# Seven products of a feed-forward half: a new order, three added in PSUM, three with both feature parts in one 512-column matmul, and a new order in the second head of the first mixer

## The edit

A wide matmul takes hi and lo features side by side (512 columns) against the hi weights and writes them to the two halves of a bank; a 256-column one then adds lo weights by hi features to the upper half. The products A11 B11, S2 T2 and A12 B21 are made so, and the second half of a round swaps banks 0 and 1. The last three products start onto the sums that lie in banks 0, 3 and 2. The adds on VectorE follow the new order, ScalarE copies one more half bank per half, and places of the other work in the lists move. The hi and lo tiles become one tensor each (h, t).

```diff
+def three_wide(k, out, wh, wl, xx, first, last, onto):
+    k.nc.tensor.matmul(out.rearrange("p (a n) -> p a n", a=2), wh, xx, start=first, stop=False, skip_group_check=onto)
+    return k.nc.tensor.matmul(out[:, HALF[1]], wl, xx[:, 0, :], start=False, stop=last, skip_group_check=onto)
...
-PRODUCTS = (("A11", "B11", 0), ("S2", "T2", 1), ("S1", "T1", 2), ("S3", "T3", 3),
-            ("A12", "B21", 1), ("S4", "B22", 2), ("A22", "T4", 3))
+PRODUCTS = (("A11", "B11", 0), ("S2", "T2", 1), ("S3", "T3", 3), ("S1", "T1", 2),
+            ("A12", "B21", 0), ("A22", "T4", 3), ("S4", "B22", 2))
+def seven_bank(k, s, b):
+    return k.bank[b ^ s if b < 2 else b][:, 0:256 if b > 1 else T]
...
         if x < 4:
-            event = ("f_p1", "f_c11", "f_c12", "f_c21")[x]
+            event = ("f_u", "f_c11", "f_c21", "f_c12")[x]
             pe.wait_ge(*(k.at(event, prior) if prior else k.at("f_h", (stage, r - 1, 1))))
         else:
-            pe.wait_ge(*k.at(("f_u", "f_e", "f_g")[x - 4], (stage, r, s)))
+            pe.wait_ge(*k.at(("f_p1", "f_u3", "f_c22")[x - 4], (stage, r, s)))
...
-            ins = three(k, k.bank[bank][:, 0:256], wh[:, w], wl[:, w], xh[:, kk, :], xl[:, kk, :],
-                        kk == 0, kk == 3)
+            if bank < 2:
+                ins = three_wide(k, seven_bank(k, s, bank), wh[:, w], wl[:, w], xx[:, :, kk, :],
+                                 x < 4 and kk == 0, kk == 3, x >= 4)
+                continue
+            ins = three(k, seven_bank(k, s, bank), wh[:, w], wl[:, w], xh[:, kk, :], xl[:, kk, :],
+                        x < 4 and kk == 0, kk == 3, x >= 4)
...
 def vector_mid(k, stage, r, s, x):
...
-        ve.tensor_tensor(u, p1, k.bank[1][:, 0:256], ADD).then_inc(*k.up("f_u", key))
+        ve.tensor_tensor(both, k.f_h[:, s, :], seven_bank(k, s, 1), ADD).then_inc(*k.dve.up())
+        ve.wait_ge(*k.dve.at())
+        ve.tensor_tensor(u, u, c22, ADD).then_inc(*k.up("f_u", key))
...
-        ve.tensor_tensor(e, u, k.bank[2][:, 0:256], ADD).then_inc(*k.up("f_e", key))
+        ve.tensor_tensor(c22, u, seven_bank(k, s, 3), ADD).then_inc(*k.up("f_u3", key))
...
-        ve.tensor_tensor(c22, e, k.bank[3][:, 0:256], ADD)
-        ve.tensor_tensor(u, u, k.bank[3][:, 0:256], ADD).then_inc(*k.up("f_g", key))
+        ve.tensor_tensor(c22, c22, seven_bank(k, s, 2), ADD).then_inc(*k.up("f_c22", key))
...
 def vector_c11(k, stage, r, s):
+    ve.wait_ge(*k.at("f_p1", key + ("C11",)))
+    x = k.f_h[:, s, HALF[0]]
+    ve.tensor_tensor(x, x, b[:, HALF[1]], ADD).then_inc(*k.up("f_c11", key))
+def vector_c21(k, stage, r, s):
+    ve.wait_ge(*k.at("f_p", key + (5,)))
+    ve.tensor_tensor(c21, u, seven_bank(k, s, 3), ADD).then_inc(*k.up("f_c21", key))
+    ve.wait_ge(*k.at("f_c21", key))
+    ve.wait_ge(*k.at("f_x1", key))
+    ve.scalar_tensor_tensor(x, x, -0.5, c21, MULT, MULT).then_inc(*k.dve.up())
 def vector_c12(k, stage, r, s):
+    ve.wait_ge(*k.at("used", AT[stage, "ab"[s], r]))
+    ve.wait_ge(*k.dve.at())
+    ve.tensor_tensor(k.f_h[:, s, HALF[1]], u, seven_bank(k, s, 2), ADD).then_inc(*k.up("f_c12", key))
...
 def scalar_first(k, stage, r, s):
-    sc.activation(k.f_h[:, s, HALF[0]], k.bank[0][:, 0:256], ACT.Copy).then_inc(*k.up("f_p1", (stage, r, s)))
+    sc.activation(k.f_h[:, s, :], seven_bank(k, s, 0), ACT.Copy).then_inc(*k.up("f_p1", (stage, r, s)))
 def scalar_products(k, stage, r, s):
+    sc.wait_ge(*k.at("f_u", key))
+    sc.wait_ge(*k.at("f_p", key + (4,)))
+    sc.activation(k.f_h[:, s, HALF[0]], seven_bank(k, s, 0)[:, HALF[0]], ACT.Copy
+                  ).then_inc(*k.up("f_p1", key + ("C11",)))
...
 # scalar_ffn, third round (r = 2)
             scalar_unit_a22(k, n)
+            scalar_unit_s(k, n)
             scalar_products(k, stage, r, 1)
-            scalar_unit_s(k, n)
 # scalar_ffn, later rounds
+        if not last:
+            n = AT[stage, "a", r + 1]
+            scalar_unit_a22(k, n)
         scalar_products(k, stage, r, 0)
         scalar_hidden_split(k, stage, r, 0)
         if not last:
-            n = AT[stage, "a", r + 1]
-            scalar_unit_a22(k, n)
 # vector_seventh
+    vector_unit_s(k, n, 0)
     vector_c11(k, stage, r, 0)
-    vector_unit_s(k, n, 0)
+    vector_c21(k, stage, r, 0)
     vector_c12(k, stage, r, 0)
...
+    vector_c21(k, stage, r, 1)
     vector_c12(k, stage, r, 1)
+    vector_unit_s(k, n, 0)
     vector_products(k, stage, r, 1)
-    vector_unit_s(k, n, 0)
 # tensor_even, second head (i = 1)
-                if kk == KD // 2:
+                if kk == 1:
                     tensor_even_sum(k, 0)
+                if kk == 2:
+                    tensor_even_pool(k, 0)
             ins.then_inc(*k.up("used", n_vg))
-            tensor_even_pool(k, 0)
 # vector_even: for i = 1 the pooling comes first, and behind vector_cross (e_ex) come
+        if i == 1:
+            vector_even_gb(k, 0)
+            vector_piece(k, n_out)
+            vector_even_out(k, 0)
 # scalar_even: for i = 1 the square, the copy of n_out, the root and the split move behind the scan's steps
```

More of the change, by code:

```diff
@@ L349, in vector_piece_half, with three @@
         ins.then_inc(*k.up("w_lo", n))
[L354 to L357, removed]
+def three(k, out, ws, wl, xs, xl, first, last, onto=False):
+    k.nc.tensor.matmul(out, ws, xs, start=first, stop=False, skip_group_check=onto)
+    k.nc.tensor.matmul(out, ws, xl, start=False, stop=False, skip_group_check=onto)
+    return k.nc.tensor.matmul(out, wl, xs, start=False, stop=last, skip_group_check=onto)
+def three_wide(k, out, wh, wl, xx, first, last, onto):
+    k.nc.tensor.matmul(out.rearrange("p (a n) -> p a n", a=2), wh, xx, start=first, stop=False, skip_group_check=onto)
+    return k.nc.tensor.matmul(out[:, HALF[1]], wl, xx[:, 0, :], start=False, stop=last, skip_group_check=onto)
 def project_step(k, n, kk, c, b):
@@ L830, with h_blocks @@
 S_BLOCK = {"S3": 0, "S1": 1, "S4": 2, "S2": 3}
-PRODUCTS = (("A11", "B11", 0), ("S2", "T2", 1), ("S1", "T1", 2), ("S3", "T3", 3),
-            ("A12", "B21", 1), ("S4", "B22", 2), ("A22", "T4", 3))
+PRODUCTS = (("A11", "B11", 0), ("S2", "T2", 1), ("S3", "T3", 3), ("S1", "T1", 2),
+            ("A12", "B21", 0), ("A22", "T4", 3), ("S4", "B22", 2))
+def seven_bank(k, s, b):
+    return k.bank[b ^ s if b < 2 else b][:, 0:256 if b > 1 else T]
 def h_block(k, stage, x):
+    both = h_blocks(k, stage, x)
+    return both[:, 0, :, :], both[:, 1, :, :]
+def h_blocks(k, stage, x):
     if x in T_BLOCK:
-        return k.t_hi[stage][:, T_BLOCK[x], :, :], k.t_lo[stage][:, T_BLOCK[x], :, :]
+        return k.t[stage][:, :, T_BLOCK[x], :, :]
     half, c = H_BLOCK["B12" if x == "T1" else x]
-    return k.h_hi[:, 4 * half:4 * half + 4, HALF[c]], k.h_lo[:, 4 * half:4 * half + 4, HALF[c]]
+    return k.h[:, :, 4 * half:4 * half + 4, HALF[c]]
 def w_blocks(k, n, unit, count):
@@ L887, in tensor_seven @@
             pe.wait_ge(*k.at("t_lo", (stage, "T3")))
-        if x == 2 and not prior:
+        if x == 3 and not prior:
             pe.wait_ge(*k.at("t_lo", (stage, "T1")))
-        (wh, wl), (xh, xl) = w_block(k, n, a), h_block(k, stage, b)
+        (wh, wl), (xh, xl), xx = w_block(k, n, a), h_block(k, stage, b), h_blocks(k, stage, b)
         for kk in range(4):
             w = slice(kk * P, (kk + 1) * P)
-            ins = three(k, k.bank[bank][:, 0:256], wh[:, w], wl[:, w], xh[:, kk, :], xl[:, kk, :],
-                        kk == 0, kk == 3)
+            if bank < 2:
[4 more added lines that the diff above has]
+                        x < 4 and kk == 0, kk == 3, x >= 4)
         if x < 6:
@@ L942, in t_place @@
         return (t_sum(k, x).rearrange("p a (b n) -> p (a b) n", n=256),) + h_block(k, stage, x)
-    return (t_sum(k, x),) + tuple(w[stage][:, T_BLOCK[x], :, :].rearrange("p (a b) n -> p a (b n)", b=2)
-                                  for w in (k.t_hi, k.t_lo))
+    return (t_sum(k, x),) + tuple(k.t[stage][:, i, T_BLOCK[x], :, :].rearrange("p (a b) n -> p a (b n)", b=2)
+                                  for i in range(2))
 def scalar_t(k, stage, x):
@@ L1058, in vector_mid @@
     ve, key = k.nc.vector, (stage, r, s)
-    u, c22, e, p1 = k.f_c[stage][:, 0, :], k.f_c[stage][:, 1, :], k.f_h[:, s, HALF[1]], k.f_h[:, s, HALF[0]]
+    u, c22 = k.f_c[stage][:, 0, :], k.f_c[stage][:, 1, :]
     ve.wait_ge(*k.at("f_p", key + (x + 1,)))
     if x == 0:
+        both = k.f_c[stage][:].rearrange("p a n -> p (a n)")
         ve.wait_ge(*k.at("f_p1", key))
-        ve.tensor_tensor(u, p1, k.bank[1][:, 0:256], ADD).then_inc(*k.up("f_u", key))
+        ve.tensor_tensor(both, k.f_h[:, s, :], seven_bank(k, s, 1), ADD).then_inc(*k.dve.up())
+        ve.wait_ge(*k.dve.at())
+        ve.tensor_tensor(u, u, c22, ADD).then_inc(*k.up("f_u", key))
@@ L1064, in vector_mid @@
     elif x == 1:
         ve.wait_ge(*k.at("f_u", key))
-        ve.tensor_tensor(e, u, k.bank[2][:, 0:256], ADD).then_inc(*k.up("f_e", key))
+        ve.tensor_tensor(c22, u, seven_bank(k, s, 3), ADD).then_inc(*k.up("f_u3", key))
     else:
```

(90 more changed lines are left out.)

## The computation

```python
def swiglu(x, w_in, w_out):                 # w_in 1024 x 5632, w_out 2816 x 1024
    gate, up = jnp.split(x @ w_in, 2, axis=-1)
    return (jax.nn.silu(gate) * up) @ w_out

h = layer_norm(DN_ALPHA * h + 0.5 * swiglu(h, ffn_w_in[i, 0], ffn_w_out[i, 0]), ln_g[i, 0], ln_b[i, 0])
```

## The kernel as it stood

| | |
|---|---|
| time, median of 3 runs | 2729.99 us (2727.78 to 2730.51) |
| profiled execution, its own time | 2725.32 us |
| its span | 2723.9 us |
| TensorE (PE) busy | 2660.0 us, 98%, 15829 matmuls |
| VectorE (DVE) busy | 1940.5 us, 71% |
| ScalarE (ACT) busy | 1064.7 us, 39% |
| GpSimd (POOL) busy | 576.6 us, 21% |
| chain that ended last | PE 77%, DVE 16%, ACT 3%, issue 3% |

### Profiler output for the unedited kernel

The page is one execution under the profiler, slowest core; times in us unless marked ns, Lnnn a source line. Parts: engine busy times, 40 slices in busy tenths (PEclk is TensorE's granted clock), DMA queues, the critical chain, the costliest instruction groups (busy, mean ns, idle before and its releaser), DMA issues.

```text
span 2723.9 us, 38343 instructions
## 1 busy us (share of the span) xinstructions
PE 2660.0 (98%) x15829; PEld 2293.0 (84%) x15829; DVE 1940.5 (71%) x2645; ACT 1064.7 (39%) x1512; POOL 576.6 (21%) x366
## 2 busy tenths in 40 slices
PE   9899999999999999999999999999999999999998
PEld 6678877678899997878899988999978778788997
DVE  7888644656888865458888788888743743888887
ACT  4444555543443325443333424443322232343342
POOL 2111000101443400002444214443000000044440
PEclk9999999999999999999999999999999999999999
DMA  9443222212333232222333323333322213233331
GB/s 300 142 143 123 63 62 62 78 57 76 116 93 109 93 109 85 71 62 78 109 109 109 109 78 109 98 105 97 133 84 102 87 65 97 62 109 94 97 120 47
DMA packets 297457, 268.31 MB, mean 99 GB/s; under 512 B 10999, under 2 KB 265217, under 8 KB 297026
## 3 DMA queue, kind: packets, MB, share of 16 engines
q1 hardware_dynamic: 294050, 256.99, 30.5%
q0 software_dynamic: 2368, 6.64, 0.8%
q10 hardware_dynamic: 864, 2.23, 0.2%
HBM read 263.72 MB, written 2.10 MB: 98 GB/s over the span
## 4 chain that ended last, share of the span: by engine, by line
PE 77%; DVE 16%; ACT 3%; issue 3%; POOL 1%; DMA 0%; DVEq 0%; SPq 0%; ACTq 0%; POOLq 0%
PE psum L355 13%; PE psum L357 13%; PE psum L356 13%; PE psum L434 6%; PE psum L435 6%; PE psum L436 6%; PE psum L411 2%; PE psum L412 2%; PE psum L413 2%; DVE acc L530 2%; DVE w_lo L340 1%; PE psum L3388 1%; DVE w_lo L1043 1%; DVE stat L679 1%; PE psum L2932 1%
## 5 line engine op out<-in xcount | busy, mean ns | idle before, releaser
L355 PE MATMUL psum<-h_hi,w_hi 128*128 128x256 f32 (+1 forms) x2224 | 720.2, 324 | 18.3 <-DVE f_cffn L1063 6.5
L357 PE MATMUL psum<-h_hi,w_lo 128*128 128x256 f32 (+1 forms) x2224 | 701.3, 315 | 0.0
L356 PE MATMUL psum<-h_lo,w_hi 128*128 128x256 f32 (+1 forms) x2224 | 700.7, 315 | 0.0
L355 PEld LDWEIGHTS psum<-h_hi,w_hi 128*128 128x128 f32 x2224 | 425.0, 191 | 53.0 <-issue 12.5
L356 PEld LDWEIGHTS psum<-h_lo,w_hi 128*128 128x128 f32 x2224 | 425.4, 191 | 28.6 <-issue 5.3
L357 PEld LDWEIGHTS psum<-h_hi,w_lo 128*128 128x128 f32 x2224 | 424.8, 191 | 27.1
L989 POOL TENSOR_TENSOR val<-w_raw 128x512 f32<-128x512 f32 x72 | 100.7, 1399 | 1353.1 <-DMA w_raw<-in_ffn_w_in 952.8
L340 DVE TENSOR_TENSOR w_lo<-w_raw,w_hi 128x2048 fp32r<-128x2048 f32 x98 | 222.8, 2286 | 149.2 <-ACT w_hi L335 141.4
L530 DVE SCALAR_TENSOR_TENSOR acc<-psum,acc 128x512 f32<-128x512 f32 x416 | 270.3, 680 | 44.1 <-PE psum L436 44.1
L355 PE MATMUL psum<-t_hiffn,w_hi 128*128 128x256 f32 x864 | 245.2, 284 | 3.5 <-DVE w_lo L1043 2.3
L356 PE MATMUL psum<-t_loffn,w_hi 128*128 128x256 f32 x864 | 244.5, 283 | 0.0
(11 more groups left out here) (442 smaller groups left out, 5482.1 us busy)
## 6 DMA issues: line engine op xcount, KB each, us to landing
w_raw<-in_ffn_w_in SPq DMA_DIRECT2D x176, 512.0 KB, 5.1
w_raw<-in_ffn_w_out SPq DMA_DIRECT2D x88, 512.0 KB, 6.4
w_raw<-in_ret_w_in SPq DMA_DIRECT2D x48, 512.0 KB, 4.6
ada_raw<-in_ada_w SPq DMA_DIRECT2D x32, 512.0 KB, 4.6
w_raw<-in_odd_w_in SPq DMA_DIRECT2D x32, 512.0 KB, 5.2
w_raw<-in_even_w_in SPq DMA_DIRECT2D x24, 512.0 KB, 6.4
w_raw<-in_gla_w_in SPq DMA_DIRECT2D x24, 512.0 KB, 4.9
ada_first<-in_ada_w SPq DMA_DIRECT2D x32, 256.0 KB, 6.6
```

Source lines behind the costliest of these rows:

```text
L355: k.nc.tensor.matmul(out, ws, xs, start=first, stop=False)
L356: k.nc.tensor.matmul(out, ws, xl, start=False, stop=False)
L357: return k.nc.tensor.matmul(out, wl, xs, start=False, stop=last)
```

## On the chip

Slower: a run takes 1.9% more time than it did.

The changed kernel takes 2780.5 us (2779.2 to 2786.4), against 2729.7 us before: ratio 1.0194, 95% interval 1.0183 to 1.0205. It is 50.8 us slower, outside the range of the prediction.

What follows compares the result with a forecast made beforehand. The prediction took TensorE, busy 98% of the span, to bound the kernel. Its terms summed as 2730 - 10.4 (wide matmuls) - 2 (second head) + 5 (C11 through ScalarE), about 2723 us, range 2711 to 2735.

Steps and rivals of the forecast that it cites:

- VectorE's extra work is off the path in most rounds: In each half, VectorE's (and ScalarE's) extra work was claimed off the path in most rounds; no time entered the sum.
- The wide matmul: In feed-forward products, two 256-column issues become one 512-column issue: 0.012 us a pair, 864 pairs, about 10.4 us less.
- The way of C11 through ScalarE: First half's last hidden-feature quarter passes ScalarE behind a weight copy, delaying the next half's second product: 0.2 us, 28 transitions, 5 us.
- The wait behind the third round: At the third round, a sum of two products holds TensorE up to 1.6 us a stage; expected about unchanged.
- The second head: Its 7.6 us wait for the scan chain's last carry, behind the pooling product and gating, shrinks: estimated 2 us less.
- a late split of these sums: Round two's weight-sum split over 1 us later, transitions losing 0.4 us instead of 0.2: about 2736 us; slower given 0.19.

## Review

### Why the prediction was wrong

**The main cause.** The change is slower because VectorE's list makes the sum U3 (the first three of the seven products added up), for which the sixth product waits, too late in the first half of nearly every round: 1.0 to 1.4 us late in the middle rounds of the second stage. Between the second product and U3, VectorE adds the first two products and then makes the 128 x 2048 lo part of the output weights (line L340). This stretch took 3.29 us before and 5.08 us after, in a round where only about 0.5 us was to spare. The longer first add (a 512-column add and a dependent 256-column one in place of one 256-column add) accounts for 0.74 us of it. The other 1.05 us appear where the dependent add and the lo part run beside GpSimd's weight sums: in the last round of the stage, where GpSimd sums nothing, the stretch takes 3.35 us and TensorE does not wait. With only the lo part moved behind three later operations, the kernel took 2735.7 us in place of 2780.5, and TensorE's 28 waits for U3, 42.3 us, became 4 of 6.7 us. That is 88% of the loss.

**The step that failed** is the clause that VectorE's extra work is off the path in most rounds; the sum put it at nothing. The prediction gives no row for it, only that TensorE has no gaps in the middle of a stage. But the absence of a gap says nothing on how near one is: in the kernel before, the sixth product's input was ready only about 0.5 us ahead of its use, which one round of both timelines shows. What the runs showed in its place is that VectorE's list is on the path in the first half of 28 rounds (seven in each of the four stages), at 42.3 us of waits. The rows to read were the second add's end and the sixth product's start, and GpSimd's sums beside them.

**The wide matmul**, predicted at 0.012 us a pair and 10.4 us in all, gives less: 0.351 us for a 512-column and a 256-column issue against 0.360 for three narrow ones, just under 0.009 us, and over 864 pairs some 7 us. With the lo part moved and the next round's A22 weight copy put back behind the split of the hidden features, the middle rounds of the second stage have no such waits left, and a round took 30.87 us against 31.06 before, 0.19 less; its 24 pairs at 0.009 us are 0.21. So the gain is there, two thirds of what was forecast, and it was covered by the waits.

**The way of C11 through ScalarE** (the first half's last sum of two products now takes a copy there, behind the rounding of the next round's weight block A22), predicted at 0.2 us at 28 transitions from a first half to a second, 5 us, was seen rightly and sized too low: with the lo part moved, putting the A22 work of ScalarE and VectorE back behind the split of the hidden features as well took 0.36 us off a round and 8.2 us off the kernel.

**The wait behind the third round**, predicted unchanged (the rows that it names lie in the fourth round), grew: from the third round to the fifth it took 5.0 us more in the second stage and 6.4 to 6.5 in the other three. In the second stage 3.3 us of this went with the lo part (70.04 to 66.73), and nearly all the rest when the third round's weight sums were also split ahead of the C11 add (to 65.26, against 65.03 before), which took 6.4 us off the kernel. The prediction named a late split of these sums, with 0.4 us at the transitions, as its way to the slower side, at 2736 us (its own terms, 5.6 us and four times a little over 1 us on top of 2723, give some 2733). Both show in the runs, at 6.4 and 8.2 us; what it did not name is the lo part.

**The second head**, predicted at 2 us less, gave none. The 7.6 us wait for the last carry of its scan chain went, but other waits in the same head took its place, the longest of 4.2 us for a level of the decay products. The last of the masks of this mixer started at 264.0 us before and 265.6 after, and the first, ahead of the second head, at 72.9 and 74.2: the stretch between did not get shorter.

**The sum.** From 2780.5 us the three moves (the lo part, the A22 work, the third round's sums) took 44.8, 8.2 and 6.4 us, the last two each on top of the first. If they added up the kernel would stand at about 2721 us, 8 below the kernel before, which is near the wide matmul's 7. All three in one kernel were not run, so this is arithmetic and not shown.

**What stays open** is the exact share of the clock. The mean granted clock was 0.995 before, 0.987 after and 0.993 with the lo part moved. The shortfall from full clock, 1.3% of 2785.0 us and 0.7% of 2734.9, is 36 and 19 us, so by these rounded means at most some 17 of the 50.1 us between these two profiled spans can be clock, while the waits for U3 fell by 35.6 us. Behind the 5.2 us wait of the fourth round in the second stage the changed kernel shows it (each window: length, busy times of the engines, granted clock, DMA share, GB/s):

```profile
1348.00:1352.00 4.00, 0.57 (x2) 0.57 (x3) 3.54 (x3) 0.00 (x0) 3.92 (x2) 0.55 0.00 0
1352.00:1356.00 4.00, 4.00 (x24) 4.00 (x23) 1.39 (x2) 0.00 (x0) 0.18 (x1) 0.60 0.29 81
1356.00:1360.00 4.00, 3.90 (x25) 3.25 (x25) 2.42 (x6) 1.74 (x4) 0.00 (x0) 1.00 1.10 353
```

After the idle time the granted clock is near half, the 1.2 GHz level, for some 4 us, and 256-column matmuls start every 0.213 us in place of 0.120: 17 of them, 1.6 us. With the lo part moved the same wait was 1.55 us and the windows around it stand at 1.00, but there the ten-microsecond window in which the third round's 2.24 us wait lies shows 0.83. So the fall stands behind different waits in the two profiled executions, and how much of the 44.8 us is clock was not separated beyond that bound.

### What to carry to other kernels

When an engine at its limit is fed by another engine's list, measure the room at each hand-over: the end of the last input against the start of what uses it. Half a microsecond of room is no room for a stretch that grows by 1.8 us, though the feeding engine is busy only 71% of the time; and 1.05 of the 1.8 us came only where a third engine, GpSimd, worked beside it. When operations in such a list grow, first move out of the way what nobody waits for soon; here one line's move was worth six times what the wide matmul gives (44.8 against 7 us).

### What the runs showed of the hardware that was not expected

VectorE's 128 x 2048 subtraction with two SBUF operands takes 2.28 us alone and up to 3.42 us beside GpSimd's sums, and a GpSimd sum of 1.31 us takes 3.21 us when it starts during it. The Trainium skill, page "SBUF — State Buffer", section "SBUF: two separate sides", says that a VectorE operation with two SBUF inputs and a GpSimd operation that reads SBUF share one pair of ports, that whichever starts first holds it for its whole instruction, and that the other waits. The trace of the changed kernel agrees: in one round the subtraction starts at 1382.01 in a sum that ends at 1383.26 and is 1.12 us longer than alone; the next sum starts at 1383.34, the subtraction ends at 1385.41, and the sum is 1.90 us longer than alone.

A matmul of 256 columns that follows a wide one starts 0.23 us after it and the next wide one 0.12 us later, no faster than in rows of one kind: the saving per pair, 0.009 us, is smaller than the 0.012 us that the intervals of separate rows (0.120 us for 256 columns, 0.228 for 512) gave.
